# Three loads for the output projection asked for earlier, and all cache copies in the gate stage

## The chip, the cores and the metric

The kernel runs on 8 cores of one Trainium2 chip. Every core computes its own slice: 2048 prompt tokens with the 2048 before them for keys and values, and 16 of the 128 sample sequences (128 sample tokens). The metric is device microseconds of the slowest core, as the median of several runs.

## What is computed

One layer of a hybrid decoder, for a prompt group and a sample group. The reference, cut to what matters here:

```python
h = x @ w_in + b_in            # q, k, v, z of mixers A and B, gates g_a, g_b
o_a = attention of mixer A (window 128, sinks)
o_b = combination of three dilated attentions (windows 128, 512, 2048)
y_a, y_b = o_a * silu(z_a), o_b * silu(z_b)
m = sigmoid(g_a) * (y_a @ w_br_a) + sigmoid(g_b) * (y_b @ w_br_b)
y = LayerNorm(alpha * x + m @ w_out)
sample_*_kv = old cache rows 8.. followed by the 8 new rows
```

The last line matters as much as the arithmetic here: every core must write updated window buffers for its 16 sample sequences, and all rows but the last 8 of each sequence are a plain copy from one DRAM tensor to another.

## The kernel before

Each engine has an instruction stream written out by hand. They follow one plan of steps (`make_plan`) through the attention stage and then one list, `items`, through the gate stage, and `out_order()` through the output stage.

**Attention stage**, from the start to about 1058 us in the profile. Four groups run after each other: B2, B1, B0 and A. The projection is cut into pieces (operations P, Z and Z2); group A is the last and has 154 of them. Input tiles, weights and sample caches come by DMAs that POOL issues, since these change float32 into bfloat16 on the way; saved tiles come back by SP's.

**Gate stage**, 1058 to 1662 us. `items` has 32 entries. An entry is one step l (0 to 16; 16 column chunks of 128, with chunk 0 in two halves at l = 0 and l = 16) and one half p of the tokens. Steps 1 to 15 have two entries (p = 0, then p = 1), steps 0 and 16 one. Entry p = 0 of a step also does the sample tokens (S), and so does the only entry of step 16. For a step, POOL loads raw gate weights (`rawA`, `rawB`: L1455 and L1456, 512 KB each as bfloat16) and branch weights (`yw`, L1460, 384 KB). TensorE runs seven gate products (M5, M2, M1, M3, M4, M7, M6, L793), then S (L831 to L836, in entries that have it), then four branch products (MA1, MB1, MA2, MB2, L816). VectorE combines the raw weights into five operands for the next step (`dve_weights`, L1243) and adds up and multiplies the products; ScalarE copies three products out of PSUM and takes sigmoids; POOL adds the halves into `mo` (L1484), and SP stores them to DRAM (`m_s`, L1642).

The order on POOL's queue in a step (`pool_output`): wait for the step's S product, load raw weights of step l + 1; the adds of entry p = 0; the adds of entry p = 1; then `yw` of step l + 1. TensorE's S of step l + 1 waits for `yw` and for rawB; VectorE's combination D3 of step l + 1 waits for rawA and rawB and stands in its queue ahead of the rest of entry p = 1 of step l. `yw` has one buffer, and so have rawB and the five combinations.

**Output stage**, from 1662 us. y tiles are made in order. The first four (n = 0) run with the output weights outermost: 512 columns of `wo` (cg 0 to 3), and for each the four tiles; 16 steps of 16 matmuls (L868) on 8 PSUM banks. A step waits on `o_free` for the step eight before it, which VectorE releases when it adds the residual row tile (`hs`, L1334). The output weights `wo` 0 to 3 are loaded by POOL (L1464, 2048 KB each as bfloat16), the m tile `mT` by SP (L1623, 2048 KB), residual rows `hs` by SP (L1628, 1024 KB each). Their places in SBUF are those of gate-stage operands of half p = 0 (wo 0, wo 1, mT 0, hs 0) and of half p = 1 (wo 2, wo 3, hs 1 to 3), so they can be loaded only when those were read for the last time: half 0 for the last time in entry 29 (l = 15, p = 0, named `last_p0`), half 1 in entry 31 (`last_it`).

In the kernel before, SP asks for mT 0 and hs 0, and POOL for wo 0 and wo 1, at the end of entry 30; wo 2, wo 3 and hs 1 to 3 follow at the end of entry 31.

**The cache copies** (`bg_copy`, L560) are issued on ScalarE's DMA queue: 80 big ones of about 1 MB (B2 and B1) and 32 small ones of 240 KB (B0) or 120 KB (A). Nobody waits for them in the kernel. In the kernel before they go out in two places: in group A of the attention stage, one big and one small for every four pieces, and in the gate stage at the top of each entry, two in entries p = 0 and one or two in entries p = 1, in steps 2 to 15. At the top of entry p = 1, ScalarE has just finished the S sigmoids of entry p = 0, which is also when POOL issues the raw weights.

## Time and profile before

| | |
|---|---|
| median of 3 runs | 1933.34 us (1932.67 to 1941.03) |
| profiled execution, its own time | 1934.33 us |
| span of its slowest core (core 5) | 1932.6 us |
| spans of the eight cores | 1893.4 to 1932.6 us |
| TensorE busy | 1821.9 us |
| VectorE, ScalarE, POOL busy | 1034.8, 611.6, 569.7 us |
| 16 DMA engines, software queue (POOL) | 39.6% of the span, 123.92 MB |
| the queue of ScalarE (cache copies) | 16.5%, 89.27 MB |
| the queue of SP | 15.5%, 96.18 MB |

All times are of one profiled execution on its slowest core and start at that core's first instruction. The share of the DMA engines is the mean over the 16 engines, so 1.00 means that all of them were moving packets all the time. "PEclk" is the granted share of TensorE's full clock. In `[0.34 <-DMA yw<-wch]` the first number is the idle time of the engine before the instruction and the name is what ended it. The time from issue to landing of a DMA includes its queueing behind others.

### The profile page before, as it was taken

How to read it: one execution, taken by the hardware profiler on the slowest of the kernel's cores; microseconds unless marked ns; L12 is line 12 of the kernel's file. 1: busy time of each engine (PE TensorE's matmuls, PEld its weight loads, DVE VectorE, ACT ScalarE, POOL GpSimd, SP SyncE). 2: the span in 40 equal slices, each digit the busy share in tenths (PEclk: the TensorE clock that was granted, in tenths of full speed). 3: DMA queues.
4: the chain of work that ended last, by engine and by line, in shares of the span. 5: the costliest groups of instructions: out<-in, count | busy, mean ns of one | idle time of the engine just before them, and what ended most of it. 6: DMA issues, size and time to landing. Idle time of an engine off the chain costs nothing.

```text
span 1932.6 us, 34270 instructions; the slowest of 8 cores (1893.4 to 1932.6 us)
## 1 busy us (share of the span) xinstructions
PE 1814.9 (94%) x11357; PEld 943.8 (49%) x11498; DVE 1034.8 (54%) x1683; ACT 611.4 (32%) x928; POOL 569.9 (29%) x1206
## 2 busy tenths in 40 slices
PE   4899989999999889999998999999999999889997
PEld 1345444446666555555554444444444544334443
DVE  1445445655666435565667754444444445149877
ACT  0343332223444435455556222222222222100000
POOL 3565545654554433222322112212112121100000
PEclk9999999999999989999999999999999999899999
DMA  9898778998798799765635556666665464997822
GB/s 153 151 161 144 134 128 150 170 168 189 150 179 155 158 174 176 156 185 151 180 87 185 127 140 153 151 156 172 161 159 170 121 180 106 194 306 241 257 81 87
DMA packets 83722, 311.56 MB, mean 161 GB/s; under 512 B 22496, under 2 KB 36320, under 8 KB 74464
## 3 DMA queue, kind: packets, MB, share of 16 engines
q0 software_dynamic: 34848, 123.92, 39.4%
q10 hardware_dynamic: 3584, 89.27, 16.2%
q1 hardware_dynamic: 45120, 96.18, 15.6%
q8 instruction: 98, 1.61, 0.4%
q14 instruction: 72, 0.59, 0.1%
HBM read 388.80 MB, written 133.69 MB: 270 GB/s over the span
## 4 chain that ended last, share of the span: by engine, by line
PE 78%; DMA 10%; ACT 3%; DVE 3%; issue 3%; POOL 1%; ACTq 0%; DVEq 0%; SPq 0%; POOLq 0%
PE p_acc L653 25%; PE p_g L793 17%; PE p_o L868 11%; PE p_g L816 8%; PE p_acc L675 6%; DMA cbk<-ck_b 3%; DMA hs<-xo 2%; PE p_g L831 2%; PE p_st L716 2%; PE p_tr L702 1%; DMA yw<-wch 1%; DMA xT<-xt 1%; DMA biasQ<-bias_b 1%; DMA w<-w_b2kv 1%; PE p_den L735 1%
## 5 line engine op out<-in xcount | busy, mean ns | idle before, releaser
L653 PE MATMUL p_acc<-w,xT 128*128 128x512 bf16 (+1 forms) x2713 | 615.8, 372 | 40.0 <-DMA w<-w_b2kv 17.9
L653 PEld LDWEIGHTS p_acc<-w,xT 128*128 128x128 bf16 x2800 | 260.8, 98 | 301.0 <-issue 69.7
L868 PE MATMUL p_o<-wo,mT 128*128 128x512 bf16 x1066 | 238.5, 384 | 15.8 <-DVE hs L1334 8.0
L957 ACT ACTIVATE PT<-p_st 128x1024 bf16<-128x1024 f32 x165 | 168.0, 1018 | 162.1 <-PE p_st L716 109.7
L675 PE MATMUL p_acc<-xT,w 128*128 128x256 bf16 x1536 | 186.4, 277 | 0.0
L868 PEld LDWEIGHTS p_o<-wo,mT 128*128 128x128 bf16 x1088 | 107.4, 99 | 146.9 <-issue 21.6
L793 PE MATMUL p_g<-xx,ct 128*128 128x512 bf16 x768 | 176.2, 379 | 1.3 <-DVE gb_t L1308 1.2
L1090 DVE TENSOR_TENSOR PT<-PT,maskt 128x1024 bf16<-128x1024 bf16 x165 | 119.0, 721 | 109.1 <-ACT PT L957 107.7
L1484 POOL TENSOR_TENSOR mo<-ga_t,gb_t 128x512 bf16<-128x512 f32 x64 | 83.2, 1303 | 301.6 <-DVE gb_t L1308 276.6
L675 PEld LDWEIGHTS p_acc<-xT,w 128*128 128x128 bf16 x1536 | 147.4, 99 | 29.1 <-issue 10.0
L793 PEld LDWEIGHTS p_g<-xx,ct 128*128 128x128 bf16 x768 | 74.8, 98 | 93.2 <-issue 4.0
L793 PE MATMUL p_g<-xx,rawa 128*128 128x512 bf16 x512 | 117.4, 382 | 0.4 <-DVE ga_t L1282 0.4
L793 PE MATMUL p_g<-xa,cd 128*128 128x512 bf16 x512 | 117.1, 381 | 0.0
L1056 DVE TENSOR_TENSOR kvf<-p_acc,biasKV 128x512 f32<-128x512 f32 (+1 forms) x90 | 57.2, 635 | 108.3 <-PE p_acc L653 72.9
L1263 DVE TENSOR_TENSOR gb_t<-p_g,gb_t 128x512 f32<-128x512 f32 x32 | 22.1, 691 | 170.7 <-PE p_g L793 170.7
L939 ACT ACTIVATE qT<-p_tr 128x512 bf16<-128x512 f32 x85 | 51.2, 602 | 145.6 <-PE p_tr L702 145.4
L1379 POOL DMA_DIRECT2D xT<-xt x73 | 40.9, 561 | 156.2 <-PE p_acc L653 140.4
L1334 DVE SCALAR_TENSOR_TENSOR hs<-hs,p_o 128x512 f32<-128x512 f32 x68 | 46.1, 678 | 70.5 <-DMA hs<-xo 47.1
L1056 DVE TENSOR_TENSOR qf<-p_acc,biasQ 128x512 f32<-128x512 f32 x85 | 58.5, 688 | 47.2 <-PE p_acc L653 43.6
L793 PEld LDWEIGHTS p_g<-xx,rawa 128*128 128x128 bf16 x512 | 50.1, 98 | 61.9 <-issue 2.8
L1420 POOL CAST qkb<-kvf 128x256 bf16<-128x256 f32 (+1 forms) x90 | 34.9, 388 | 153.9 <-PE p_tr L702 146.7
L793 PEld LDWEIGHTS p_g<-xa,cd 128*128 128x128 bf16 x512 | 50.0, 98 | 60.9 <-issue 1.6
(157 smaller groups left out, 2507.7 us busy)
## 6 DMA issues: line engine op xcount, KB each, us to landing
sst_b<-cache_b ACTq DMA_DIRECT2D x64, 1020.0 KB, 8.3
xT<-xt POOLq DMA_DIRECT2D x73, 512.0 KB, 10.3
hs<-xo SPq DMA_DIRECT2D x17, 1024.0 KB, 9.5
cbk<-ck_b POOLq DMA_DIRECT2D x16, 1024.0 KB, 11.4
y<-hs SPq DMA_DIRECT2D x16, 1024.0 KB, 7.6
sst_b<-cache_b ACTq DMA_DIRECT2D x16, 1008.0 KB, 7.9
xs<-xT SPq DMA_DIRECT2D x17, 512.0 KB, 9.0
xT<-xs SPq DMA_DIRECT2D x17, 512.0 KB, 7.8
```

The source lines that it names most:

```text
L653: mm = e.matmul(p_acc[st["bank"]][:, 0:st["w"]], lhsT=xT[n % 4][:, k, :], rhs=wslot[st["slot"]][:, k, 0:st["w"]], start=(k == 0), stop=(k ...
L675: mm = e.matmul(p_acc[st["bank"]][:, j * 256:(j + 1) * 256], lhsT=wslot[st["slot"]][:, k, cw * 128:(cw + 1) * 128], rhs=xall[:, s0:s0 + 2, ...
L793: mm = e.matmul(it["bank"][nm][:], lhsT=w[:, k, :], rhs=xp[p][src][:, :, k, :], start=(k == 0 and nm not in ("M7", "M6")), stop=(k == 7), ...
L816: mm = e.matmul(it["bank"][nm][:], lhsT=yw[:, k + (0 if a else 8), :], rhs=y, start=(k == 0), stop=(k == (7 if a else 3)))
L868: mm = e.matmul(po[b][:], lhsT=mT[n % 2][:, k, tl * 128:(tl + 1) * 128], rhs=wo[cg][:, k, :], start=(k == 0), stop=(k == 15))
L939: e.activation(out=qT[:, st["j0"] // 4, t["fi"] % 2], in_=p_tr[:].rearrange("p (a b) -> p a b", a=4), func=AF.Copy).then_inc(tr_free, 1)
L957: e.activation(out=PT[st["u"] % 2][:], in_=p_st[:], func=AF.Exp, scale=SCALE).then_inc(exped, 1)
L1056: e.tensor_tensor(out=dst, in0=p_acc[st["bank"]][:, 0:st["w"]], in1=bias, op=ALU.add).then_inc(acc_free[st["bank"]], 1)
L1090: e.tensor_tensor(out=pt, in0=pt, in1=m, op=ALU.mult).then_inc(masked, 1)
L1334: e.scalar_tensor_tensor(out=hc, in0=hc, scalar=ALPHA, in1=po[b][:], op0=ALU.mult, op1=ALU.add).then_inc(o_free, 1)
L1379: e.dma_start(out=xT[t["n"] % 4], in_=xt_d[t["ti"]]).then_inc(x_in[t["n"] % 4], 16)
L1484: e.tensor_tensor(out=mo[r % 3][:], in0=gA[i][:], in1=gB[i][:], op=ALU.add).then_inc(m_rdy, 1)
```

## The change

It has two parts, in three streams.

- ScalarE (`act_attention`, `act_output`): no copy is issued during attention any more. In steps 1 to 14 of the gate stage, at the top of each entry, three big copies go out, and with them one small one (two in steps 1 and 2). These are 28 entries; the last ones find the list of big copies nearly empty. Steps 15 and 16 have none.
- POOL (`pool_output`): `wo` 0 is asked for at the end of entry 29 instead of entry 30; `wo` 1 stays at the end of entry 30; `wo` 2 and 3 come ahead of the two big adds of entry 31 instead of behind them.
- SP (`sp_output`): mT 0 and hs 0 are asked for after the stores of entry 29 instead of entry 30. hs 1 to 3 are asked for at the top of entry 31, after a wait for TensorE's product M1 of that entry, and so ahead of its three stores.

```diff
--- before.py
+++ after.py
@@ -906,19 +906,9 @@
         z_sig = sem("z_sig")
 
         def act_attention(e):
-            big, small = list(bg_big), list(bg_small)
-            a0, a1 = G["A"]["first_piece"], G["A"]["end_piece"]
-            piece = 0
             for st in steps:
                 t, op = st["t"], st["op"]
                 g, n = t["g"], t["n"]
-                if op in ("P", "Z", "Z2"):
-                    piece = st["i"]
-                    if a0 + 10 <= piece < a1 - 24:
-                        if piece % 4 == 0 and big:
-                            bg_copy(e, big.pop(0))
-                        if piece % 4 == 2 and small:
-                            bg_copy(e, small.pop(0))
                 if op == "Z" and st["h"] == 1:
                     e.wait_ge(acc_full[st["bank"]], st["use"] + 1)
                     c4 = st["c4"]
@@ -983,14 +973,16 @@
                     e.wait_ge(pv_done, st["un"]["last_u"] + 1)
                     e.activation(out=accN[:, :, sl(t["col0"], 128, t["cstep"])], in_=p_ot[:].rearrange("p (a b) -> p a b", a=4),
                                  func=AF.Copy).then_inc(fin_act, 1)
-            return big + small
-
-        def act_output(e, big):
+
+        def act_output(e):
+            big, small = list(bg_big), list(bg_small)
             for it in items:
                 q, c, b = it["q"], it["c"], it["bank"]
-                for _ in range(0 if not 2 <= it["l"] < 16 else 2 if it["p"] == 0 else 1 + (it["l"] % 3 > 0)):
-                    if big:
-                        bg_copy(e, big.pop(0))
+                if 1 <= it["l"] < 15:
+                    for todo, n in ((big, 3), (small, 2 if it["l"] < 3 else 1)):
+                        for _ in range(n):
+                            if todo:
+                                bg_copy(e, todo.pop(0))
                 for nm, dst, old in (("M5", gB[0], "T1"), ("M2", gA[1], "T2"), ("M1", gA[0], "T1")):
                     e.wait_ge(g_full, it["full"][nm])
                     if q:
@@ -1008,8 +1000,7 @@
                     for j, col in enumerate((12, 28)):
                         cols = slice(128 * j, 128 * j + 128)
                         e.activation(out=sS[:, cols], in_=b["S"][:, cols], func=AF.Sigmoid, bias=bfm[:, col + c:col + c + 1]).then_inc(sig_rdy, 1)
-            for c in big:
-                bg_copy(e, c)
+            assert not big and not small
             for x in out_order():
                 if not x["last"]:
                     continue
@@ -1024,8 +1015,8 @@
             e.wait_ge(bfm_in, 16)
             e.activation(out=nbfm[:], in_=bfm[:, 0:12], func=AF.Copy, scale=-1.0).then_inc(nb_set, 1)
             e.wait_ge(nb_set, 1)
-            big = act_attention(e)
-            act_output(e, big)
+            act_attention(e)
+            act_output(e)
 
 
 
@@ -1475,6 +1466,9 @@
                     if it["s_no"]:
                         e.wait_ge(ms_out, 16 * it["s_no"])
                     e.tensor_tensor(out=moS[:], in0=tS[:, 0:128], in1=tS[:, 128:256], op=ALU.add).then_inc(m_rdy, 1)
+                if it is last_it:
+                    load_wo(e, 2)
+                    load_wo(e, 3)
                 for nm, a, b in (("T1", "MA1", "MB1"), ("T2", "MA2", "MB2")):
                     i = int(nm[1]) - 1
                     e.wait_ge(gated, max(it["gated"][a], it["gated"][b]))
@@ -1486,11 +1480,9 @@
                     e.wait_ge(g_full, it["full"][it["order"][-1]])
                     load_yw(e, l + 1)
                     if l == 15:
-                        load_wo(e, 0)
                         load_wo(e, 1)
-                if it is last_it:
-                    load_wo(e, 2)
-                    load_wo(e, 3)
+                if it is last_p0:
+                    load_wo(e, 0)
 
         def pool_program(e):
             x_part(e, tiles[0])
@@ -1633,6 +1625,10 @@
 
             for it in items:
                 c, p = it["c"], it["p"]
+                if it is last_it:
+                    e.wait_ge(g_full, it["full"]["M1"])
+                    for i in range(1, 4):
+                        load_h(i)
                 if it["samp"]:
                     e.wait_ge(m_rdy, it["m"]["S"])
                     e.dma_start(out=m_s[4][:, c, 0:128], in_=moS[:]).then_inc(ms_out, 16)
@@ -1640,12 +1636,10 @@
                     r = it["mo"][nm]
                     e.wait_ge(m_rdy, it["m"][nm])
                     e.dma_start(out=m_s[2 * p + i][:, c], in_=mo[r % 3][:]).then_inc(m_out[r % 3], 16)
-                if it["l"] == 15 and it["last"]:
-                    m_stored(last_p0["mo"]["T2"] + 1)
+                if it is last_p0:
+                    m_stored(it["mo"]["T2"] + 1)
                     load_m(0)
                     load_h(0)
-            for i in range(1, 4):
-                load_h(i)
             m_stored(n_mo)
             e.wait_ge(ms_out, 16 * 16)
             load_m(1)
```

## Rows read from the trace of the kernel before

**Rows 1.** The page: its span, and busy time, share and count of TensorE.

```profile
span 1932.6 us, 34411 instructions; the slowest of 8 cores (1893.4 to 1932.6 us)
...
PE 1821.9 (94%) x11498; PEld 941.0 (49%) x11498; DVE 1034.8 (54%) x1683; ACT 611.6 (32%) x928; POOL 569.7 (29%) x1206
```

**Rows 2.** Stretches: us; busy PE, PEld, DVE, ACT, POOL; clock; DMA share; GB/s.

```profile
1620.00:1640.00 20.00, 20.00 (x95) 9.08 (x93) 10.63 (x18) 5.27 (x9) 4.06 (x5) 1.00 0.40 74
...
1660.00:1680.00 20.00, 10.85 (x43) 4.35 (x41) 1.64 (x3) 0.00 (x0) 3.58 (x4) 0.74 1.01 208
...
1700.00:1720.00 20.00, 8.85 (x34) 3.47 (x32) 2.77 (x4) 0.00 (x0) 0.00 (x0) 0.74 0.99 282
```

**Rows 3.** Timeline, gates to output: start us, us, engine line op [idle before <-releaser].

```profile
1645.11 1.07 POOL L1464 DMA_DIRECT2D wo<-wo  x2
1645.18 0.32 SPq L1623 DMA_DIRECT2D mT<-m_s  x1
...
1664.75 1.72 SPq L1628 DMA_DIRECT2D hs<-xo  x3
...
1671.13 33.00 PE L868 MATMUL p_o<-wo,mT 128*128 128x512 bf16 x144 [9.15 <-DMA wo<-wo]
...
1714.45 0.69 DVE L1334 SCALAR_TENSOR_TENSOR hs<-hs,p_o 128x512 f32<-128x512 f32 x1 [28.99 <-DMA hs<-xo]
...
1715.29 5.05 PE L868 MATMUL p_o<-wo,mT 128*128 128x512 bf16 x14 [11.15 <-DVE hs L1334]
```

**Rows 4.** TensorE's waits, 684 to 1058 us: total us, times, longest us.

```profile
PE p_acc L666 <- DMA w<-w_za: 6.9, 1, 6.9
...
PE p_cu L752 <- DMA cbk<-ck_b: 4.8, 1, 4.8
```

**Rows 5.** DMA queues and issues, 1361 to 1398 us: packets, MB, share of 16 engines.

```profile
q10 hardware_dynamic: 128, 4.18, 37.3%
q0 software_dynamic: 432, 1.44, 22.5%
...
sst_b<-cache_b ACTq DMA_DIRECT2D x4, 1020.0 KB, 8.6
```

**Rows 6.** The chain that ended last, two gate steps: start us, us, what.

```profile
1323.17 0.22 PE p_g L836 x4
...
1360.16 0.24 PE p_g L836 x4
...
1361.51 16.93 DMA rawb<-wch
...
1387.25 7.86 DMA yw<-wch
...
1397.65 0.22 PE p_g L836 x4
```

**Rows 7.** rawb from issue to landing: issued 1620.9, 1287.5, 1547.0 and 1137.9 us.

```profile
DMA to landing us min/median/max: 10.2/10.2/10.2
...
DMA to landing us min/median/max: 11.6/11.6/11.6
...
DMA to landing us min/median/max: 15.3/15.3/15.3
...
DMA to landing us min/median/max: 17.8/17.8/17.8
```

**Rows 8.** yw from issue to landing: issued 1123.6 us, then all 17.

```profile
DMA to landing us min/median/max: 10.5/10.5/10.5
...
DMA to landing us min/median/max: 4.7/7.2/14.9
```

**Rows 9.** ScalarE's timeline: the copies issued ahead of that yw of rows 6.

```profile
1382.93 1.15 ACTq L560 DMA_DIRECT2D sst_b<-cache_b  x2
```

**Rows 10.** TensorE's timeline: two starts after a wait, as rows 3.

```profile
1094.73 1.01 PE L831 MATMUL p_g<-xs_t,rawa 128*128 128x128 bf16 x8 [2.57 <-DVE ga_t L1272]
...
1163.39 1.89 PE L793 MATMUL p_g<-xx,ct 128*128 128x512 bf16 x8 [0.58 <-DVE gb_t L1308]
```

## The prediction

> **What bounds the kernel now.** I read the busy times first: TensorE works in 1821.9 of 1932.6 us [rows 1], so only about 110 us can be won, and a change that moves DMAs wins what TensorE waits for DMAs, or adds to it. Next I read stretches around the two places that the change touches, to see where TensorE stands. From 1662 on it has a hole at the start of the output stage: it is busy in 10.85 of 20 us and in 8.85 of 20 us, while the DMA engines are full (1.01, 0.99); just before, in 1620 to 1640, they are at 0.40 [rows 2]. The timeline says what ends the two stalls: 9.15 us for wo 0, then 11.15 us for VectorE, which itself stood 28.99 us for a residual row tile, hs 1 [rows 3]. Then the waits of group A in attention, where 30 big copies go out (154 pieces, 120 of them in the allowed range, one in four): two waits of TensorE for DMAs, 6.9 and 4.8 us [rows 4]. Last the gate stage, which receives the copies. A gate step is 37.0 us from the end of one S to the next (1323.4 to 1360.4), and one in which the raw weights land late is 37.5 (1360.4 to 1397.9) with the chain no longer on TensorE but on two DMAs, rawb (16.93) and yw (7.86) [rows 6]. So this stage stands just at the edge of a second bound. That is the view that decides here.
>
> **What the change costs and brings, part by part.**
>
> *Output loads.* The run of full DMA engines lasts from 1645 to about 1720. Its big terms: wo is 4 x 2.1 MB, and the software queue needs 22.5% of 37 us for 1.44 MB [rows 5], 5.8 us a MB, so 12.1 us each, 48.5 in all. An entry without S is (37.0 - 2.5) / 2 = 17 us. wo 0 was asked for at 1645 [rows 3], at the end of entry 30, and is now one entry sooner, at 1628; mT 0 and hs 0 some 10 us sooner (SP first waits for its stores to land); hs 1 to 3 when M1, the third product of entry 31, is done, near 1647 instead of 1664.75 [rows 3]; wo 2 and 3 ahead of two adds, about 5 us sooner. In 1620 to 1640 the engines are 60% idle [rows 2], so about 10 us of the 75 us of work come forward. TensorE can then start at about 1662 and wants one wo every 14 us (64 matmuls; the 144 after 1671.13 took 33.0 with some slow ones, 0.22 each [rows 3]): wo 3 at 1704, hs 1 to 3 between 1693 and 1701. All lands by 1709 or so (1719 less 10). I take 4 us of stalls that are left. Both stalls of before (20.3 us) came with the clock at 0.74 of full in their stretches [rows 2]; the slow matmuls behind each cost another 1.5 us or so (a half-rate stretch of 10.4 of the 20 us holds the 9.15 of stall and at least 1.25 of work). Gain 23 - 4 = 19, say **20 us**; bounds 10 (only the first stall goes) and 24.
> The earlier issues cost nothing on their queues: POOL's two wo issues (1.07 us [rows 3]) fall before its last adds but within its wait for VectorE; yw of step 16 now stands behind wo 0 in POOL's queue, which may cost up to 3 us at the last S and is in the 4. SP's new wait for M1 has three stores of entry 31 behind it, which come ten microseconds later anyway; they queue behind 3 MB of hs, but only mT 1 needs them, 50 us on.
>
> *Copies out of attention.* The za weights and the cache tile that TensorE waited for were queued with copies; with none there, both should be in time. 6.9 + 4.8 [rows 4] plus about 1 us of slow clock behind each: **13 us**. Bounds: 0 (the weights are late on their own) and 15. The 60 issues taken off ScalarE's queue (two take 1.15 us [rows 9]) lie mostly in its waits.
>
> *Copies into the gate stage.* 28 entries now carry three big copies and a small one, where two or one went. In bytes there is room: in 1361 to 1398 four copies take 37.3% of the engines, 3.45 us each, and POOL's loads 22.5% [rows 5]; six copies make some 21 us, plus 8 for the loads and 3 to 4 for stores and small copies: 33 of 37. But the loop is bound by landing times, not by bytes. From rows 6, one turn of it: S ends (1360.4), rawb is issued 1.1 us later, lands after L = 16.93, VectorE and POOL need 8.8 us to the issue of yw (1378.4 to 1387.25), yw lands after Y = 7.86, S runs 2.7. Sum 37.4, as seen. TensorE's own work is 37.0, so L + Y may reach 24.4 without loss.
> L by the number of big copies issued with the raw loads: none 10.2, one 11.6 (one of four, all within 0.9 of it), two 15.3 to 17.8 [rows 7]: nine cases, the middle one 16.0, that of rows 6 at 16.93. The second copy cost 4.3, and a copy is 3.45 of engine work, so three big and a small one give 16.0 + 3.8 + 0.4 = 20.2. Bounds 16.9 (the third copy queues behind) and 22.
> Y has a median of 7.2 [rows 8], with two copies issued 4.3 us ahead (1382.93 against 1387.25 [rows 6, 9]), and was 10.5 in the first step that had copies [rows 8]. Three copies are 10.4 us of engine work, so a third one is still under way when yw is issued: 7.2 + 3.7 = 10.9. Bounds 7 and 13.
> So a turn is 1.1 + 20.2 + 8.8 + 10.9 + 2.7 = 43.7, which is 6.7 over 37.0. The wait now falls just ahead of S, and after such a wait of 2.57 us the first eight matmuls of S took 1.01 us [rows 10], about twice the rate of four in 0.22 [rows 6]; if half of the 2.5 us of S ran so it would be 1.3 us more. I count half of that: 7.4 a step.
> Thirteen steps (1 to 13) have both late landings: 13 x 7.4 = 96. Step 14 has a late rawb, but no copies ahead of the next yw: about 3. Step 1's yw has copies ahead of it where none were: about 4. Sum **+103 us**. The low bound comes from another path: with rawb late, product M1 of the next step waits for the branch product of this one (start 1163.39, 7.7 us after rawb landed at 1137.9 + 17.8 [rows 7, 10]); from there S is 8.6 us away (40 matmuls). That makes a turn L + 20.1 even if Y does not move, 40.3 or 3.3 over, 14 x 3.3 = 46 us.
>
> The Trainium skill, "DMA: Bandwidth & Descriptors", section "Queues, rings and completion order", says that each engine takes turns between the queues a whole packet at a time. Here a copy's packets are 4.18 MB / 128 = 33 KB and POOL's 1.44 MB / 432 = 3.3 KB, so by that rule a copy packet (1.7 us of an engine) takes turns with a raw one (0.3) and copies get 85% of an engine: copies end at 2 + 10.35/0.85 = 14.2, and the rest of the raw loads 4.3 later, L = 18.9 with the small copy. By this rule the sum would be 1.3 x 14 = 18 us lower; the measured steps with two copies (15.3 to 17.8) lie above its 15.0.
>
> **The sum.** 1934.3 (the profiled execution's own time) - 13 - 20 + 103 = 2004. That execution lies 1.0 us over the median, so I predict 2003.
>
> **The rivals.**
> *The stage absorbs the copies, and the kernel gets faster.* If ScalarE's third copy goes behind the raw loads, L stays at 16.9 and Y at 8, a turn is 37.5, 14 x 0.5 = 7 us lost and 33 won: 1907. For it: 33 of 37 us of engine work fit, and a raw load is issued before the third copy. Against it: the second copy's step in L was more than its own work, and two copies already landed ahead of the raw loads in every step. The turning point is L + Y = 26.8 (2.4 us a step, 33 in 14). Chance 0.12.
> *Only the raw loads are late.* Y stays near 7.5 since the step is longer, and the M1 path sets the turn: +46, 1947. With L between 18 and 21 this gives 1920 to 1960. For it: a longer step leaves the engines idler. Chance 0.15.
> *The slow clock spreads.* If each step holds several waits of 2.5 us (M5, M1, S), half of its 37 us could be slow in part, or L reaches 22 and Y 13: 11.5 a step, 2055 or more. For it: the slow S [rows 10]; against: in the step of rows 6 the late landings cost no more than their own 0.5 us. Chance 0.07.
> *The parts do not bring what they should*: wo 3 and hs late as before, za late by itself; 33 becomes 10, 2027. It lies in the range of the forecast. Chance 0.04. The forecast itself, all terms within their bounds, 1965 to 2050: 0.62.
>
> **The numbers.** About 0.5% (9.7 us) is what a measurement of this kernel can tell from no change. Faster: the first rival, and a sliver of the second, 0.13. Within 0.5%: the lower half of the second, 0.07. Slower: the rest, 0.80. The range leaves out the first rival and the worst of the third: 1928 to 2055.
>
> **What would show it.** Right: the gate steps of 1 to 13 are 42 to 45 us apart; rawb lands after 19 to 21.5 us and yw after 10 to 12; TensorE waits at L831 for yw, more than 2 us each; the first matmul of L868 follows the last L816 within 1 us, and attention has no wait for w_za over 1 us. Wrong, if the steps stay under 39 us; then L or Y did not grow, and I misread who is served first. Wrong in size, if the M1 wait and not yw ends the stall.

## The result, and the profile after

The changed kernel takes 2091.82 us, median of four runs (2089.19 to 2095.31), against 1937.18 us for the kernel before beside it: a ratio of 1.0782, interval 1.0748 to 1.0817. That is 7.8% slower. The direction was forecast, the size was not: the forecast was a loss of 70 us, and 155 were measured; the result lies outside the range of 1928 to 2055. The profiled execution spans 2087.6 us on core 5; the other cores 2070.2 to 2087.2. In some executions of these kernels the cores of one die, or of both, show a lower granted clock and take some per cent longer; the times and ratios below leave those executions out.

The page of the changed kernel: busy times, DMA share and GB/s in 40 slices, then the chain by engine and by line.

```profile
span 2087.6 us, 34412 instructions; the slowest of 8 cores (2070.2 to 2087.6 us)
PE 1863.8 (89%) x11498; PEld 965.8 (46%) x11498; DVE 1034.1 (50%) x1683; ACT 610.8 (29%) x928; POOL 569.5 (27%) x1206
...
DMA  9897859998888511112467777767666765698842
GB/s 151 148 168 143 148 101 172 178 181 159 160 162 166 108 42 35 32 35 57 162 170 173 172 170 170 170 167 164 164 164 168 179 162 151 127 213 275 276 144 81
...
PE 56%; DMA 30%; DVE 4%; issue 4%; ACT 3%; POOL 2%; DVEq 0%; SPq 0%; ACTq 0%; POOLq 0%
```

The DMA share is 1 tenth in four slices of the attention, whose copies are gone, and the chain is on DMAs for 30% of the span. One more thing stands there: from slice 21 to 33, the gate stage, GB/s is nearly flat, 162 to 179, while the engines are busy for only 0.6 to 0.8. That alone shows no limit, since a slice of 52 us holds about one gate step and so always the same bytes.

Three stages, read from the timeline of each kernel:

| stage | before | after | difference |
|---|---|---|---|
| start to the second rawa request | 1058.3 | 1041.9 | -16.4 |
| from there to the last gate product's end | 603.7 | 796.6 | +192.9 |
| output stage | 270.6 | 249.1 | -21.5 |

The two outer stages did what the change meant. The gate steps are 51 us apart where they were 37 (the rawa requests at 1103.05, 1155.61, ... 1714.86: twelve gaps, 51.0 on average). One turn, from the chain of waits (start, us, what), answers to [rows 6]:

```profile
1414.09 0.52 POOL rawa L1446
1414.61 22.15 DMA rawb<-wch
...
1445.58 14.44 DMA yw<-wch
1460.15 3.57 PE p_g L831 x32
1463.73 0.83 PE p_g L834 x8
...
1465.91 21.47 DMA rawb<-wch
```

rawb takes 22.15 us where it took 16.93, yw 14.44 where it took 7.86, and S some 4.8 us where 2.5 had been usual. Over the stage rawb lands after 7.5 to 24.2 us, 22.3 in the middle, and yw after 5.1 to 18.7, 13.6 in the middle. The waits between 1100 and 1745 (us in total, times, longest), of TensorE and of VectorE:

```profile
DVE ct L1234 <- DMA rawa<-wch: 73.2, 13, 7.7
...
PE p_g L831 <- DMA yw<-wch: 63.3, 12, 7.3
...
PE p_g L793 <- DVE ga_t L1273: 59.7, 13, 6.3
...
DVE cd L1234 <- DMA rawb<-wch: 48.3, 13, 4.5
```

The second wait of TensorE is for VectorE by name, but VectorE stood for the raw weights: it is the late raw load. The slow first matmuls of S are in the timeline, and ahead of the output stage they are gone, as is the hole of [rows 2, 3]:

```profile
1460.15 1.01 PE L831 MATMUL p_g<-xs_t,rawa 128*128 128x128 bf16 x8 [6.03 <-DMA yw<-wch]
...
1838.69 31.24 PE L868 MATMUL p_o<-wo,mT 128*128 128x512 bf16 x144
1872.10 8.15 PE L868 MATMUL p_o<-wo,mT 128*128 128x512 bf16 x37 [2.16 <-DVE hs L1325]
```

The DMA view of that turn (1414.7 to 1466.0) answers to [rows 5]. The last fence is the same view of the kernel before, 1361 to 1398: its first line stands one line above those of [rows 5], and I had not weighed it.

```profile
DMA packets 1411, 8.55 MB, mean 167 GB/s; under 512 B 384, under 2 KB 896, under 8 KB 1312
...
q10 hardware_dynamic: 256, 6.51, 45.4%
q0 software_dynamic: 432, 1.44, 21.7%
```

```profile
DMA packets 1281, 6.19 MB, mean 167 GB/s; under 512 B 320, under 2 KB 832, under 8 KB 1216
```

Both turns move their bytes at 167 GB/s: 8.55 MB in 51.3 us, 6.19 MB in 37.0. Over the longer stretch of 1300 to 1600 us the rates (last column) of cores 4 and 5 are these, first before, then after:

```profile
1300.00:1600.00 300.00, 299.06 (x1635) 146.60 (x1650) 132.99 (x211) 79.90 (x128) 58.55 (x66) 1.00 0.60 157
1300.00:1600.00 300.00, 299.66 (x1650) 146.47 (x1649) 132.85 (x210) 80.05 (x129) 56.66 (x64) 1.00 0.60 158
...
1300.00:1600.00 300.00, 242.89 (x1206) 119.77 (x1205) 98.03 (x155) 59.25 (x94) 41.42 (x47) 0.91 0.70 172
1300.00:1600.00 300.00, 242.55 (x1208) 120.09 (x1207) 95.73 (x153) 58.45 (x94) 42.37 (x48) 0.90 0.70 169
```

The two cores together went from 315 to 341 GB/s, 8% more, where the copies of a turn had grown by more than half (4.18 to 6.51 MB). The experiments had to tell whether 341 is a limit.

### The profile page after: what moved, and what is told of

Its sections match the earlier page's. It is cut to its first block, busy times and chain, and to the rows that moved or that the text cites. A ratio compares the mean times of both kernels' runs of the same rounds, so it can differ in the third digit from the quotient of the medians.

```text
span 2087.6 us, 34412 instructions; the slowest of 8 cores (2070.2 to 2087.6 us)
## 1 busy us (share of the span) xinstructions
PE 1863.8 (89%) x11498; PEld 965.8 (46%) x11498; DVE 1034.1 (50%) x1683; ACT 610.8 (29%) x928; POOL 569.5 (27%) x1206
## 4 chain that ended last, share of the span: by engine, by line
PE 56%; DMA 30%; DVE 4%; issue 4%; ACT 3%; POOL 2%; DVEq 0%; SPq 0%; ACTq 0%; POOLq 0%
PE p_acc L653 25%; DMA rawb<-wch 14%; PE p_o L868 10%; DMA yw<-wch 8%; PE p_acc L675 6%; PE p_g L793 3%; PE p_g L831 2%; DMA hs<-xo 2%; DMA xx<-xs 2%; PE p_st L716 1%; PE p_tr L702 1%; DMA xT<-xt 1%; POOL mo L1478 1%; DMA biasQ<-bias_b 1%; PE p_g L816 1%
## 5 line engine op out<-in xcount | busy, mean ns | idle before, releaser
L653 PE MATMUL p_acc<-w,xT 128*128 128x512 bf16 (+1 forms) x2800 | 631.5, 372 | 34.8 <-DMA w<-w_b2kv 18.6
L793 PE MATMUL p_g<-xx,rawa 128*128 128x512 bf16 x512 | 140.4, 436 | 59.7 <-DVE ga_t L1273 59.7
L793 PEld LDWEIGHTS p_g<-xx,rawa 128*128 128x128 bf16 x512 | 54.8, 109 | 141.4 <-issue 98.6
L831 PE MATMUL p_g<-xs_t,rawa 128*128 128x128 bf16 x256 | 30.0, 288 | 87.4 <-DMA yw<-wch 65.6
L1254 DVE TENSOR_TENSOR gb_t<-p_g,gb_t 128x512 f32<-128x512 f32 x32 | 22.1, 691 | 165.5 <-PE p_g L793 165.5
L995 ACT ACTIVATE ga_t<-ga_t,bfm_sb 128x512 f32<-128x512 f32 x64 | 46.2, 722 | 197.4 <-DVE ga_t L1263 163.6
L929 ACT ACTIVATE qT<-p_tr 128x512 bf16<-128x512 f32 x85 | 51.2, 602 | 144.0 <-PE p_tr L702 143.9
L1446 POOL DMA_DIRECT2D rawa<-wch x17 | 9.1, 532 | 299.8 <-PE p_g L836 276.8
## 6 DMA issues: line engine op xcount, KB each, us to landing
cbk<-ck_b POOLq DMA_DIRECT2D x16, 1024.0 KB, 11.9
```

Source lines behind the costliest of these rows:

```text
L653: mm = e.matmul(p_acc[st["bank"]][:, 0:st["w"]], lhsT=xT[n % 4][:, k, :], rhs=wslot[st["slot"]][:, k, 0:st["w"]], start=(k == 0), stop=(k ...
L793: mm = e.matmul(it["bank"][nm][:], lhsT=w[:, k, :], rhs=xp[p][src][:, :, k, :], start=(k == 0 and nm not in ("M7", "M6")), stop=(k == 7), ...
L831: e.matmul(b[:, 128 * j:128 * j + 128], lhsT=(w0 if k < 8 else w1)[:, k % 8, :], rhs=xs[:, k, :], start=(k == 0), stop=(k == 15))
L929: e.activation(out=qT[:, st["j0"] // 4, t["fi"] % 2], in_=p_tr[:].rearrange("p (a b) -> p a b", a=4), func=AF.Copy).then_inc(tr_free, 1)
L995: e.activation(out=v[:], in_=v[:], func=AF.Sigmoid, bias=bfm[:, col + c:col + c + 1]).then_inc(sig_rdy, 1)
```

## The experiments

Landings are medians from issue to landing. The copy loop in the diffs is the one in ScalarE's gate stage. What is left out stands with each expectation.

**1. The loads alone, twice.** The kernel before with the POOL and SP parts of the change; copies as before.

```diff
+                if it is last_it:
+                    e.wait_ge(g_full, it["full"]["M1"])
+                    for i in range(1, 4):
+                        load_h(i)
...
-                if it["l"] == 15 and it["last"]:
+                if it is last_p0:
```

> The kernel before with the POOL and SP parts of the change alone; the copies stay where they were. Theory: the output stage gains what the two traces show, 270.6 to 249.1 us from the last gate product to the end, less about 2 us for yw of step 16 that now stands behind wo 0: 1937 - 19 = 1918 us, gate steps unchanged at 37.0. Rival: the gain came from the longer quiet time in the changed kernel (its steps 15 and 16 have no copies), and with copies in steps 14 and 15 the loads are late again: 1925 or more, with over 5 us of TensorE's waits left at the start of the output stage.

> The kernel before with the load part of the change alone, again, on the same chip as the run with copies in the output stage beside it, as the line to which that one is compared. Expected: a ratio of 0.990 to 0.995 to the kernel before, as the first time (0.9922).

Measured: ratio 0.9922 (0.9879 to 0.9965), and on another chip 0.9910 (0.9871 to 0.9949). So the load part is worth 15 to 17 us where I had written 20; the intervals allow 7 to 25 and do not reach zero. The output stage starts straight behind the gates, and one wait of 2 to 6 us is left on each core, for VectorE, behind hs (3.17 here):

```profile
1677.34 31.24 PE L868 MATMUL p_o<-wo,mT 128*128 128x512 bf16 x141
1711.75 18.50 PE L868 MATMUL p_o<-wo,mT 128*128 128x512 bf16 x83 [3.17 <-DVE hs L1334]
```

**2. The copies taken out of attention, and nothing else.**

```diff
-                    if a0 + 10 <= piece < a1 - 24:
-                        if piece % 4 == 0 and big:
...
```

> The kernel before with the 60 copies of attention left out (those rows of the updated caches are not written) and everything else as it was. Theory: the first gate weights are issued 16 us sooner (947 instead of 963 on the slowest core), as in the changed kernel; the gate stage keeps 37.0 to 37.5 us a step if the offset between the cores of a pair has no part in it, and the kernel ends at 1937 - 16 = 1921 us or up to 10 less. Rival: with no copies in attention the two cores of a pair enter the gate stage less than 10 us apart instead of 26, their copies meet, L is over 17 in the steps with two copies, steps are 38 us or more, and the kernel wins nothing.

Measured: 1950.72 us in one run. In the kernel before, one core of each pair spans 1893 to 1899 us and the other 1927 to 1933; here seven cores span 1904 to 1923, and core 4 takes 1949.2, with a few gate steps of 41 to 48 in which rawb took up to 21.0 and yw 14.1, although the gate copies were those of before. The cores of a pair now reached the gates 11 to 17 us apart instead of 20 to 27. So a landing can be as late as 21 us without a third copy of the core itself, as the rival had it, and the slowest core gained nothing. It is one execution, and only core 4 of eight was late.

**3. The copies issued later.** First behind ScalarE's copy of M1, 9 to 11 us behind the raw request; then in the same place but only once the load that they could overtake has landed (the wait shown, and one for yw_in in the p = 0 entry); then all of a step's copies in the p = 1 entry, behind the landing of raw, as the diff has it.

```diff
-                if 1 <= it["l"] < 15:
...
                     e.activation(out=dst[:], in_=b[nm][:], func=AF.Copy).then_inc(copied, 1)
+                if 1 <= it["l"] < 15 and it["p"] == 1:
+                    e.wait_ge(rawB_in, 16 * (it["l"] + 2))
+                    for todo, n in ((big, 6), (small, 4 if it["l"] < 3 else 2)):
...
```

> The changed kernel with every copy of an entry issued behind ScalarE's copy of product M1 instead of at the top of the entry, some 10 us behind the raw loads (p = 1) and some 3 us behind yw (p = 0). Same copies, same bytes in each step. Theory (landing times in the loop S, rawb, yw, S): rawb lands in 10 to 13 us, yw in 5 to 7, gate steps 1 to 14 are 37 to 38 us and the kernel is at 1937 - 16 - 20 = 1901 us, between 1895 and 1915. Rival (the bytes of six copies a step are too many for the stage): steps stay near 51 us and the time near 2090.

> The changed kernel with the same copies (3 big and 1 or 2 small an entry), each entry's issued behind ScalarE's copy of M1 as in the run with the late issue, but only once the load that they could overtake has landed: the raw weights of the next step for the p = 1 entry, the yw part of this step for the p = 0 entry. Nothing is left out. Theory (a load of small packets is held for as long as copies with 64 KB packets are in flight, whichever was issued first): a p = 1 entry's four copies start some 11 us into the step and run to about 25 us, so yw, asked for about 22 us in, is held only a few us (landing 8 to 11); a p = 0 entry's run from about 30 us on over the next raw request at 37 and hold it for some 5 to 8 us (landing of rawb 14 to 18). Steps of 39 to 45 us, total 1950 to 2020. Rival (what counts is the bytes that the stage must move, so that six big copies a step cost the same wherever they are issued): steps of 50 us or over, total 2080 or over.

> The changed kernel with all copies of a step (6 big, 2 or 4 small) issued in its p = 1 entry, behind the copy of M1 and once the next step's raw weights have landed; none in the p = 0 entry. Nothing is left out. Theory: the raw load is met by no copy and lands in 8 to 10 us; the copies run from about 11 us to about 33 us into a step of 37, and yw, asked for about 22 us in, lands with the last of them, some 10 to 13 us later, when PE needs it about 14 us after the request. So steps of 37 to 40 us, total 1900 to 1950, at or under the kernel before. Rival (bytes): steps of 50 us, total 2080 or over. Between them (yw held for as long as 20 us by copies of both cores of a pair): steps of 43 to 46.

Measured: 2188.46 us (ratio 1.1251, 1.1169 to 1.1332), 2092.12 us (one run) and 2156.8 us (two runs, 2156.23 and 2157.39). None met my expectation. In the first rawb landed after 41.0 us on the slowest core, core 4: copies issued 9 us behind one at 1330.8 landed within 29 us, before it, and those of the entry before stood ahead of it. On cores 2 and 7 it was yw instead, at 29 us. In the second the steps were 51.8 us on average, as the rival on bytes said. The third shows most; its DMA view, core 0, 1300 to 1600:

```profile
rawb<-wch POOLq DMA_DIRECT2D x5, 512.0 KB, 8.3
...
yw<-wch POOLq DMA_DIRECT2D x5, 384.0 KB, 27.0
```

No copy met the raw load, and it landed in 8.3 us as expected. But I had given the copies 22 us (six at 3.45), and they held yw for 27: TensorE stood up to 18.6 us at each S. A copy's price of 3.45 us, read off [rows 5], was wrong. The first and the third also show that the bytes are a floor and not the whole price: with the same bytes they took 97 and 65 us more than the changed kernel, and core 0 of the third moved only 151 GB/s.

**4. Half of the copies, in the one entry or in the other (p == 0); two big ones in each; and no small ones.**

```diff
-                if 1 <= it["l"] < 15:
+                if 1 <= it["l"] < 15 and it["p"] == 1:
...
-                    for todo, n in ((big, 3), (small, 2 if it["l"] < 3 else 1)):
+                    for todo, n in ((big, 2), (small, 2 if it["l"] < 3 else 1)):
...
+                    for todo, n in ((big, 3),):
```

> The changed kernel with copies at the top of entries p = 1 only; those of entries p = 0 are left out, so half of the rows of the updated caches are not written. Theory: rawb is as late as in the changed kernel (21 to 23 us), yw lands in 5 to 6. The turn by way of yw is 1.1 + 22 + 8.8 + 5.5 + 2.7 to 4.8 = 40 to 42, that by way of M1 is 22 + 20.1 = 42: steps of 41 to 44 us. Rival (bytes): half the bytes, steps of 37.

> The changed kernel with copies at the top of entries p = 0 only; those of entries p = 1 are left out, so half of the rows of the updated caches are not written. Theory: rawb lands in 8 to 11 us, as with no copies, and yw, issued about 25 us after S as TensorE's work allows, lands after 11 to 14: turn 25 + 13 + 2.7 to 4.8 = 41 to 43 us, TensorE waits only ahead of S. Rival (bytes): steps of 37.

> The changed kernel with two big copies at the top of an entry instead of three; the last 24 big copies are left out, so part of the rows of the updated caches is not written. Theory (each copy more on the queue adds its whole 64 KB packet, 4 to 5 us, to L and Y): L 17, Y 8 to 9.5, sum 25 to 26.5, steps of 38 to 40 us, where the kernel before, with the same two copies and its pairs of cores 26 us apart, has 37.0 to 37.5. Rival (the loss is in the attention copies' absence, which puts the two cores of a pair into step): L 19 or more and steps of 42 or more.

> The changed kernel without its 32 small copies (left out: those rows of the updated caches are not written). Theory: a small copy is a packet of 7.7 or 15 KB per engine and adds under 1 us to L and to Y: L 21 to 21.5, Y 13, steps 48.5 to 50 instead of 50.4, about 15 to 25 us in all. Rival (number of packets in the queue, not their size, sets the wait): a small copy costs what a big one does, L 18, Y 10, steps of 43 us.

Measured: 1971.91, 1976.47, 1957.59 and 2073.33 us, one run each; steps of 42.4, 41.9, 40.5 and 49.5 us (the same twelve gaps each). Copies beside raw alone gave rawb 20.8 and yw 8.0, where 5 to 6 was expected for yw; copies beside yw alone 13.5 and 12.8, where 8 to 11 was expected for rawb, although the core's own copies had been issued some 23 us ahead of it and had all landed within 16.3. What delayed it by 5 us over the 8.3 of experiment 3 is then the other core of the pair: during one such load, 1354.7 to 1368.3, core 0 moved 97 GB/s and core 1, which copied, 190, while on cores 3, 5 and 7 of the same run the middle rawb landed after 8.0 to 8.2. The first two show that the bytes of a step are not the whole price: in 1300 to 1600 the p = 1 kernel moved only 130 GB/s and was still slow, because its four copies meet the one load that is waited for. While they do, the rate is high. Here are the 17.4 us of its fastest raw load, on core 5 and then on core 4:

```profile
1386.90:1404.30 17.40, 17.40 (x82) 7.90 (x81) 5.02 (x8) 2.52 (x4) 3.56 (x5) 1.00 0.92 271
...
1386.90:1404.30 17.40, 15.27 (x71) 6.60 (x70) 9.26 (x15) 4.68 (x7) 3.00 (x3) 1.00 0.34 68
```

That is 339 GB/s for the pair. In the slowest one, 24.2 us on core 0, core 0 moved 206 GB/s and core 1 moved 83. The kernel with two big ones is beyond the 38 to 40 expected and moved 163 GB/s. The last met its 48.5 to 50 and shows that the small copies cost 1 to 2 us a step.

**5. Each copy in two halves of its columns, in runs of 1 KB.**

```diff
-            e.dma_start(out=sst[nm][s, r0 - 8:r0 - 8 + n, :], in_=cache[nm][s, r0:r0 + n, :]).then_inc(bg_done, 16)
+            w = 512 if nm != "A" else 256
+            for h in range(2):
+                cols = slice(h * w // 2, (h + 1) * w // 2)
+                e.dma_start(out=sst[nm][s, r0 - 8:r0 - 8 + n, cols], in_=cache[nm][s, r0:r0 + n, cols]).then_inc(bg_done, 16)
```

> The changed kernel with each cache copy cut into two DMAs of half the columns, so that it moves in runs of 1 KB (A: 512 B) instead of 64 KB; same bytes, same issue points, twice the issues on ScalarE's queue (0.5 us each). Theory (a DMA engine takes turns between the queues by packets, and POOL's 4 KB packets each wait for a copy packet of 64 KB that lasts 3 to 6 us): rawb lands in 11 to 16 us instead of 22, yw in 6 to 10 instead of 14, gate steps 37 to 42 us instead of 50. Rival (the copies hold the engines or the DRAM for their bytes, whatever the packets): rawb still lands at 20 us or later, since small packets are no faster, and steps stay at 48 or more.

Measured: 2135.95 us in one run, with steps of 54 us and 162 GB/s. rawb landed after 14.8 us, as the theory had it (yw after 10.7, just over its 10), where it had taken 22.3: against 1 KB packets the load got through sooner. The time went elsewhere, as the timeline of core 2 shows (ACTq is ScalarE's queue issuing DMAs):

```profile
1428.68 18.91 ACTq L563 DMA_DIRECT2D sst_b<-cache_b  x6
...
1449.93 0.60 ACT L995 ACTIVATE gb_t<-p_g 128x512 f32<-128x512 f32 x1 [20.90 <-issue]
...
1450.67 5.17 PE L796 MATMUL p_g<-xx,ct 128*128 128x512 bf16 x16 [8.66 <-ACT gb_t L995]
```

Six issues held ScalarE for 18.91 us, its copy of M5 was late, and TensorE waited 8.66 us for that. Here the size of packets changed who was first, and did not make room.

**6. The copies by themselves.** Behind the last output tile nothing else moves. One kernel issues 40 copies at once and 12 one by one; the other three sets of 16, whole, in four row blocks, and in halves of the columns, each set behind a wait for the one ahead.

```diff
+            for c in big[:40]:
+                bg_copy(e, c)
+            e.wait_ge(bg_done, 16 * 40)
+            for k, c in enumerate(big[40:52]):
+                bg_copy(e, c)
+                e.wait_ge(bg_done, 16 * (41 + k))
```

> The kernel before with the load part of the change and without any cache copy in the attention or the gate stage; 40 big copies (1020 KB each) are issued at once by ScalarE behind the last tile of the output stage, where nothing else moves, and then 12 more, each only when the one ahead has landed. The other 28 big and all small copies are left out. It measures the disputed rate by itself: copies of all eight cores, no loads. Theory A (copies are bound by what the chip's copies move together, whatever meets them): 40 copies take about 4.9 us each, 196 us, some 210 GB/s by the window view, as in the copies-only stretches of the run with all copies behind the raw load. Theory B (copies and loads only spoil each other's order in the 16 engines, copies alone are much faster): 40 copies in 100 to 130 us, 2.5 to 3.3 us each, 320 GB/s or more. A lone copy lands in 6 to 7 us by both. In the stages ahead of them, now without copies, steps of the gate stage take 36.5 to 37.3 us and rawb lands in 7.5 to 9 us by both; total 1905 + 196 + 80 = 2180 by A, 2090 to 2115 by B.

> The kernel of the tail measurement (load part of the change, no cache copy in the attention or the gates), with another tail behind the output stage: 16 big copies (1020 KB each) whole, then 16 cut into four blocks of rows each, then 16 cut into two halves of the columns (runs of 1 KB), each set issued at once and only when the set ahead has landed. The other 32 big and all small copies are left out. Theory (the copies of all eight cores share a rate, 166 GB/s a core in the tail before, whatever the size of a packet): 16 copies take 100 us in the first set and 95 to 105 us in the second; the third takes as long if ScalarE can issue it in that time (the run with half-column copies had issues of 1 us median and 12 us at most, so 32 of them take 40 to 100 us). Rival (64 KB packets of a copy are themselves slow): the second set at 80 us or less, the third at 60 us or less.

Measured: 169 GB/s in the first run with 40 at once (first row below) and the same 169 with one at a time (second row). The expectation of 4.9 us a copy was too low still: 1.04 MB at 169 GB/s is 6.2 us. The run took 2219.84 us; another execution of the same kernel took 6905, with the two cores of each pair alike and the pairs at 2.4, 5.1, 3.4 and 6.9 ms. It has no trace and stays unexplained. Columns of the windows: stretch, us, five engines, clock, DMA share, GB/s.

```profile
1900.00:2130.00 230.00, 0.00 (x0) 0.00 (x0) 0.00 (x0) 0.00 (x0) 0.00 (x0) 0.50 0.99 169
2150.00:2218.00 68.00, 0.00 (x0) 0.00 (x0) 0.00 (x0) 0.00 (x0) 0.00 (x0) 0.50 0.55 169
```

The three sets of the second run, core 5 (queue, packets, MB, share of the engines), in 104, 103 and 97 us:

```profile
q10 hardware_dynamic: 512, 16.71, 92.9%
...
q10 hardware_dynamic: 2048, 16.72, 93.2%
...
q10 hardware_dynamic: 16800, 16.71, 82.5%
```

33 times as many packets, and the same time within 7%: the size of a packet is not what limits a copy. (The last 13 us of the third set, after 2177, ran at the double rate that is read below; at the rate of the rest it would have taken some 110 us.) What limits it shows at the end of the same run, where the cores finish at different times: core 3 at 2169.8 and core 4 at 2177.0, the other two here after 2184. Three stretches of 4 us on three cores:

```profile
core 2: us, PE busy (x) PEld busy (x) DVE busy (x) ACT busy (x) POOL busy (x), PEclk, DMA share, GB/s
2158.00:2162.00 4.00, 0.00 (x0) 0.00 (x0) 0.00 (x0) 0.00 (x0) 0.00 (x0) 0.50 0.95 169
2170.00:2174.00 4.00, 0.00 (x0) 0.00 (x0) 0.00 (x0) 0.00 (x0) 0.00 (x0) 0.50 1.01 328
...
core 3: us, PE busy (x) PEld busy (x) DVE busy (x) ACT busy (x) POOL busy (x), PEclk, DMA share, GB/s
2158.00:2162.00 4.00, 0.00 (x0) 0.00 (x0) 0.00 (x0) 0.00 (x0) 0.00 (x0) 0.50 0.83 170
2170.00:2174.00 4.00, 0.00 (x0) 0.00 (x0) 0.00 (x0) 0.00 (x0) 0.00 (x0) 0.65 0.02 2
...
core 5: us, PE busy (x) PEld busy (x) DVE busy (x) ACT busy (x) POOL busy (x), PEclk, DMA share, GB/s
2158.00:2162.00 4.00, 0.00 (x0) 0.00 (x0) 0.00 (x0) 0.00 (x0) 0.00 (x0) 0.50 0.88 161
2170.00:2174.00 4.00, 0.00 (x0) 0.00 (x0) 0.00 (x0) 0.00 (x0) 0.00 (x0) 0.50 0.94 162
2178.00:2182.00 4.00, 0.00 (x0) 0.00 (x0) 0.00 (x0) 0.00 (x0) 0.00 (x0) 0.50 1.00 341
```

When core 3 is done, core 2 doubles, 169 to 328 GB/s, while core 5 stays at 162: its neighbour, core 4, still copies (172 in that stretch). When core 4 is done too, core 5 goes to 341. Cores 0 and 6 do the same behind cores 1 and 7 (174 to 319, 169 to 333). So the rate is shared by the two cores of a pair, 0-1, 2-3, 4-5, 6-7, and by no others, and a core's own engines can copy at 340. A pair that only copies moves 338 GB/s, and the pair 4-5 of the changed kernel moved 341 in its gate stage: it stood about at this limit. The DMA share tells nothing of it: 0.95 and 1.01 in the two rows of core 2, 0.99 and 0.55 in the two rows at 169. The Trainium skill, "HBM Reference", "Specifications (TRN2)", says that the two cores of a pair share one memory of about 716 GB/s, some 358 a core. A copy reads and writes each byte, so two cores at 169 make 676 GB/s on it, and one at 338 makes the same 676; the trace agrees, 6% under the page's figure.

**7. A version that keeps what helped.** With the load part, the copies of attention were moved: later and closer together; or the ones around the w_za load into the output stage, behind finished tiles, the second time with the gate copies of l = 15 moved there too.

```diff
+                    if a0 + 44 <= piece < a1 - 24:
...
+                if i >= 5 and big:
+                    bg_copy(e, big.pop(0))
```

> The kernel before with the load part of the change, and with its attention copies kept but placed some 34 pieces later and closer together (every third piece from 44 pieces after the start of group A to 8 before its end), so that the w_za load and the qk and kv weights of that stretch meet none; the copies of the gate stage stay as they were (at most two big ones an entry). Theory: the w_za wait of 6.9 us goes, the later ones may come back in part: 5 to 12 us under the run with the load part alone, so 1917 to 1925, ratio 0.986 to 0.990. Rival (a denser row of copies delays the loads of the late attention or the first gate weights as much): no gain over the load part alone, ratio 0.992 to 0.995.

> The kernel before with the load part of the change; the eight or so big copies that the attention issued around its w_za load go to the output stage instead, one behind each finished tile from the fifth on, where the DMA engines are busy for 0.1 to 0.9 of their time; the other attention copies and those of the gates stay. All copies are made. Theory (a copy costs only where a load that is waited for meets it; the output stage after its first 60 us has none): the w_za wait of 6.9 us goes and nothing comes back, so 5 to 9 us under the run with the load part alone: ratio 0.986 to 0.990, 1910 to 1920 us. Rival (the residual rows are late behind copies, or other waits of the attention take its place): ratio 0.992 or above.

> The run with copies in the output stage, with its two new waits taken out: the gate stage issues none at l = 15 (there they held the first m tile for 10 us at the first output product), and the eleven or so left go behind the finished tiles of the output stage from the sixth on. All copies are made. Theory: the 10 us at the first output product go, and nothing comes back: a ratio of 0.985 to 0.991 to the kernel before, 5 to 10 us under the load part alone. Rival (the slowest of eight cores is set by copies of the two cores of a pair meeting in the first gate steps, which this leaves as they are): ratio 0.991 to 0.997, the median of the cores lower but not the slowest one.

Measured: the first has one run, 1970.76 us, where the kernel before had 1935.74 to 1958.48 beside it; a gain was not seen, and the expectation of 1917 to 1925 not met. The second has a ratio of 1.0009 (0.998 to 1.0038): its profile shows TensorE waiting 10.0 to 11.9 us for mT at the first output product on seven of the eight cores (8.6 on the other), behind copies that the gates now issued at l = 15. The third issues none there, and that wait is gone on every core. It has 0.9958 (0.9925 to 0.9991), as a later mT, behind the copies of the output stage, was 14.6 us late on its slowest core and up to 18.9 on others. Neither is better than the load part alone, which had 0.9910 (0.9871 to 0.9949) on the chip of the third; the intervals of these two overlap. My claim that a copy costs nothing in the output stage fell, since mT is awaited there. What of the loss is due to that was not separated. The load part alone has the lowest ratio of the study.

## Why the prediction was wrong

The order and the places were right: steps lengthen, by rawb and by yw; TensorE waits at L831 for yw; the output stage follows the gates at once; w_za is no longer waited for. The step that failed is "In bytes there is room", with its sequel "the loop is bound by landing times, not by bytes".

It priced a copy by the engines' busy time, 3.45 us, and made 33 of 37 us of that. Engines' busy time is not the resource. The transfers share the memory of a pair, about 167 GB/s a core with this mix, and a turn of the kernel before with four copies in it stood at that rate already: 6.19 MB in 37 us. So a big copy costs 1.04 / 0.167 = 6.2 us, and the changed turn of 8.55 MB needs 8.55 / 0.167 = 51.2 us. 51.3 was measured; the forecast was 44.4. That it comes out to 0.1 us is luck, since the rate from 1103 to 1755 is 172 and would give 49.7.

For the whole stage the bytes leave a rest. The change brings 30 big copies and 30 small ones into it, 31.3 MB and 5.6 MB (16 small ones of 240 KB, 14 of 120), together 36.9 MB. Before, the stage moved 91.3 MB in its 604 us, 151 GB/s. The sum, 128.2 MB, takes 768 us at 167 GB/s, which makes +164, against the +193 measured. The changed stage in fact moved 132.0 MB, as output loads came forward into it; at 167 these are 790 of its 797 us. So the bytes explain 164 to 187 of the 193 us; the rest was not traced to a cause.

Term by term:

- *Output loads*, forecast -20: measured -15 and -17 alone, -21.5 in the stage's length. Within the bounds of 10 to 24.
- *Attention*, forecast -13, bounds 0 to -15: measured -16.4, a little outside; the cbk wait (2.6 us left) did not go wholly, but others eased.
- *L*, forecast 20.2, bounds 16.9 and 22: measured 22.1 to 22.3. I extrapolated from landings with two copies (16.0) by 3.8 for the third and 0.4 for a small one; together they cost about 6, and their 1.04 and 0.12 MB at the shared rate are 7.
- *Y*, forecast 10.9, bounds 7 and 13: measured 13.6, 14.4 in the turn shown. Same error.
- *S*, forecast 2.7 and half a slow clock: measured 4.8 after each wait. TensorE's clock in the turn was 0.90 of full on average, and the first eight matmuls took 1.01 us as in [rows 10]. I had counted half of what the row showed.
- The turn: 1.1 + 22.2 + 8.8 + 14.4 + 4.8 = 51.3. The third rival (L 22, Y 13, 11.5 a step, 2055 or more, chance 0.07) was nearest, but its price stopped short too, as its bounds came from turns in which the other core of the pair was often between its copies. That is argued, not shown, from one fact: the cores of a pair made their second rawa request 20 to 27 us apart before (1058.6 and 1031.9 on cores 0 and 1) and 5 to 9 us apart after (1033.9 and 1041.4). How much of the loss comes of that, and how much of the bytes alone, no run separates.

The Trainium skill's rule that engines take turns between queues by whole packets ("DMA: Bandwidth & Descriptors", "Queues, rings and completion order") had given L = 18.9 here. That 1 KB packets let rawb land in 14.8 us agrees with it; the total time did not follow from it. The packet of 33 KB in that working was an average: 1020 KB on 16 engines are 64 KB each, so of the 128 packets of four copies 64 carry the data, and the others next to nothing.

What stays open: the halved kernels took about 42 us a step at 128 to 130 GB/s, under the pair's rate on average. For the p = 1 kernel the landing-time sum holds, as L + Y = 28.8 is 4.4 over the 24.4 that may be had and the step was 5.4 over 37.0. The pair moved 339 GB/s during its fastest raw load and 289 during its slowest, so the shared memory has a part in L = 20.8; how much of it is that, and how much one core's packets queueing, was not separated.

## What to carry to other kernels

Read GB/s beside the DMA share, and add the two cores of a pair: the share did not tell whether memory was full (169 GB/s came with 0.99 and with 0.55), and a DRAM-to-DRAM copy takes its bytes there twice. Before moving background transfers into a stage, divide the stage's bytes after the move by the rate that both cores of a pair reach together; if the result exceeds the stage, the rest is lost time wherever the copies are issued. It is a floor: the order can add to it, as the runs with copies issued late show. And price a transfer from a stretch in which the neighbouring core does the same, since the two cores of a pair share the rate.

## What was not expected of the hardware

- Copies from DRAM to DRAM run at 169 GB/s a core while both cores of a pair copy, 40 at once or one by one, in packets of 33, 8 or 1 KB on average, and at 301 to 341 once the other core is done.
- A load in flight was overtaken by copies issued 9 us later: rawb took 41 us on the slowest core.
- Issuing a copy in runs of 1 KB holds ScalarE for 0.8 to 12.0 us each, 1.0 in the middle, against 0.52 (before) and 0.60 (after) in the middle for a whole copy.
